# The first quarter of x and the first value unit in halves, fewer fillers, another order in attention

## The chip, the cores and the metric

The kernel runs on the eight cores of one Trainium2 chip, all with the same program. The metric is the device time in microseconds of the slowest core. Each core reads its own window of the input and the same weights from memory and writes 64 of the 512 output rows. There is no exchange between cores.

## The reference, cut to what matters

One decoder layer on x of 512 rows by 1024 columns, all in float32:

```python
proj = jnp.einsum('bsd,dn->bsn', x, w_in[l])
fq, fk, fv, ff, mq, mk, mv, lx, lg = jnp.split(proj, IN_SPLITS, axis=-1)
log_f = jax.nn.log_sigmoid((ff + b_fgate[l]).astype(jnp.float32))
y_fox = fox_attention(heads(fq, N_FOX), heads(fk, N_FOX), heads(fv, N_FOX), log_f)
y_moba = moba_attention(heads(mq, N_MOBA), heads(mk, N_MOBA), heads(mv, N_MOBA))
h_lru = rglru_branch(lx, conv_w[l], conv_b[l], w_rgate[l], b_rgate[l], w_igate[l], b_igate[l], lru_lambda[l])
y_lru = jax.nn.gelu(lg) * h_lru
y = headwise_rmsnorm(jnp.concatenate([y_fox, y_moba, y_lru], axis=-1), out_norm_g[l])
x = layer_norm(ALPHA * x + jnp.einsum('bsm,md->bsd', y, w_out[l]), ln1_g[l], ln1_b[l])
hid = jax.nn.silu(jnp.einsum('bsd,df->bsf', x, w_ffn_gate[l])) * jnp.einsum('bsd,df->bsf', x, w_ffn_up[l])
x = layer_norm(ALPHA * x + jnp.einsum('bsf,fd->bsd', hid, w_ffn_down[l]), ln2_g[l], ln2_b[l])
```

The fox group is causal softmax attention with six heads of 64 and a bias from the cumulative log of a forget gate. The moba group, six heads of 64, attends to its own block of 256 keys and to chosen earlier blocks; with 512 rows that is all earlier keys. The recurrent group has 256 channels: a convolution of width 4, two gates, and a linear recurrence over the rows.

## The kernel before

**Tiling.** Each core holds a window of x that ends with its own 64 rows, transposed to 1024 by 512: eight row tiles c of 128, brought in four units ("X", 0 to 3) of two tiles. The weights of the input projection come in units of up to 128 by 1024: "VM" (moba values and the forget gate's columns, two c per unit), "LX" (recurrent input), "K" 0 to 5 (keys of a pair of heads: 0 to 2 moba, 3 to 5 fox), "QG" (queries and the Gelu branch, own rows only), "VF" (fox values); then "O" for the output projection, "GU" and "DN" for the feed-forward part.

**Split products.** What needs the whole window is computed as three products in fp32r: ScalarE rounds a unit to its high part (x_high, high), VectorE subtracts it from the raw unit for the low part (x_low, low; for "VF" it is GpSimd), and TensorE adds hi x hi, hi x lo and lo x hi. Four slots of parts are used in turn.

**Queues.** Every engine has one hand-written order and waits on semaphores. SyncE issues all DMAs in the order of use. A raw slot is loaded again when its last reader is done; five more slots open with lru_done, sixteen with the use of the four VF units, seven with the last of the probabilities times values.

**TensorE's order.** A warm-up of 38 transposes of the identity (L1161), first_values(0) and (1) (L1018), lru_columns(0) and (1), values of VM 2 and 3 with four gate products, keys(0), the eight QG units into one bank, three c of keys(1). Then the rows of qg are transposed (L1184), which needs the copy that ScalarE made (L625), suffix_sums() for the forget gate (L1103), the rest of keys(1) around turn_sums(), score(0), and from there for each pair p: five c of keys(p + 2), transpose_p(p) (L1121), three c, score(p + 1) (L1094), probs_times_values(p), with mean_square(k) (L1144) between. Then the four units of fox values (L1062 to L1064), whose banks the mean squares share: values("VF", 0) waits for the last mean square that was issued to be read. Then the output projection, 38 fillers over the first layer norm, and the feed-forward part.

**The other two in attention.** For pair p, VectorE adds the mask and takes the row maximum (mask_scores, L778), ScalarE exponentiates (L560), VectorE normalises (L785), TensorE transposes, ScalarE copies (pt_copy). ScalarE also copies keys (k_high) and VectorE makes their low part (k_low). square(k), mean_square(k), rms(k) and norm(k) are the head-wise norm; NORMS lists the tiles of each k: three moba pairs, the two recurrent tiles together, then three fox pairs. VectorE computes the forget gate's log_sigmoid in short steps (L724 to L741, L865 to L873), the recurrence in recur(0) and recur(1) (L813), and q_lo (L888).

## Time and profile before

| | us |
|---|---|
| median of 3 runs (209.04 to 209.29) | 209.21 |
| the profiled execution | 209.88 |
| its spans, by core | 205.0, 208.2, 206.4, 206.5, 205.9, 207.5, 207.3, 206.0 |
| busy on core 1: TensorE products | 192.0 (92%) |
| weight loads of TensorE (beside the products) | 138.2 (66%) |
| VectorE, ScalarE, GpSimd | 75.1, 61.2, 14.1 |
| moved by DMA | 55.02 MB, 264 GB/s |

A span is the time from the first to the last instruction of a core. The page shows core 1, the slowest. Busy time of an engine is the sum of its instructions; the granted clock is the share of full speed that TensorE was given. A row's bracket says how long its engine was idle just before it and what ended that.

### The profile page before, as it was taken

Reading aid. Unit: us, or ns where it says so; the run is one execution under the profiler, and the core shown is the slowest. Engines: PE = TensorE matmul, PEld = TensorE weight load, DVE = VectorE, ACT = ScalarE, POOL = GpSimd, SP = SyncE. Lnnn points to the kernel's source line nnn. Section 1 sums busy time; section 2 is a strip of 40 time slices with the busy share of each in tenths; the row PEclk is TensorE's granted clock in tenths of the full one; section 3 lists DMA queues with packets and bytes.
Section 4 is the critical chain, followed back from the end, with each engine's and each line's share of the span. In section 5 each row is a group of like instructions: output and inputs, shape, how many; then the busy total and the mean of one; then the engine's idle time right before and its main releaser. Section 6 shows DMA issues by size and latency. Waiting matters only on the chain.

```text
span 208.2 us, 2817 instructions; the slowest of 8 cores (205.0 to 208.2 us)
## 1 busy us (share of the span) xinstructions
PE 192.0 (92%) x1117; PEld 138.2 (66%) x1117; DVE 75.1 (36%) x167; ACT 61.2 (29%) x109; POOL 14.1 (7%) x25
## 2 busy tenths in 40 slices
PE   6899999999869899998599999999999999999960
PEld 6798888773457688786499976487754646464410
DVE  0468892257996542350402011380210100101135
ACT  2556432279734546144302110340000000000020
POOL 7500000000000032031200000000000000000000
PEclk9999999999979999999669999999999999999998
DMA  5999999999999993209306999999999999999301
GB/s 147 252 328 299 355 318 343 340 317 297 292 301 348 357 329 134 101 6 295 102 3 206 320 253 342 341 339 341 320 357 342 315 273 314 268 405 367 155 0 50
DMA packets 16349, 55.02 MB, mean 264 GB/s; under 512 B 2000, under 2 KB 2256, under 8 KB 16336
## 3 DMA queue, kind: packets, MB, share of 16 engines
q1 hardware_dynamic: 16336, 54.84, 80.7%
q8 instruction: 9, 0.15, 0.3%
q14 instruction: 4, 0.03, 0.1%
HBM read 54.57 MB, written 0.26 MB: 263 GB/s over the span
## 4 chain that ended last, share of the span: by engine, by line
PE 61%; DMA 15%; DVE 10%; ACT 6%; issue 3%; SPq 3%; DVEq 0%; ACTq 0%
PE psum L1258 19%; PE psum L1077 13%; DMA raw<-in_w_k 8%; DMA raw<-in_w_lx 6%; PE psum L1062 3%; PE psum L1063 3%; PE psum L1003 3%; PE psum L1001 3%; PE psum L1002 3%; PE psum L1064 3%; SPq L449 3%; PE psum L1133 3%; PE psum L1011 2%; PE psum L1267 2%; ACT w_hi L530 1%
## 5 line engine op out<-in xcount | busy, mean ns | idle before, releaser
L1001 PE MATMUL psum<-x_hi,w_hi 128*128 128x512 f32 x64 | 27.1, 423 | 0.0
L1002 PE MATMUL psum<-x_lo,w_hi 128*128 128x512 f32 x64 | 26.1, 408 | 0.0
L1003 PE MATMUL psum<-x_hi,w_lo 128*128 128x512 f32 x64 | 25.9, 404 | 0.0
L1062 PE MATMUL psum<-w_hi,x_hi 128*128 128x384 f32 (+1 forms) x48 | 18.0, 374 | 2.5 <-ACT norms L583 2.5
L1258 PE MATMUL psum<-raw,x_t 128*64 128x256 f32 x168 | 19.5, 381 | 0.0
L695 ACT ACTIVATE silu<-psum 128x256 f32<-128x256 f32 (+1 forms) x6 | 2.2, 366 | 56.0 <-PE psum L1267 56.0
L530 ACT ACTIVATE w_hi<-raw 128x1024 fp32r<-128x1024 f32 (+2 forms) x16 | 15.2, 951 | 9.9 <-DMA raw<-in_w_k 5.3
L390 DVE TENSOR_TENSOR w_lo<-raw,w_hi 128x1024 fp32r<-128x1024 f32 (+1 forms) x12 | 13.6, 1137 | 10.1 <-ACT w_hi L530 9.9
L1063 PE MATMUL psum<-w_lo,x_hi 128*128 128x384 f32 (+1 forms) x48 | 17.3, 360 | 0.0
L1064 PE MATMUL psum<-w_hi,x_lo 128*128 128x384 f32 (+1 forms) x48 | 17.2, 358 | 0.0
L1258 PEld LDWEIGHTS psum<-raw,x_t 128*64 128x64 f32 x168 | 12.3, 137 | 6.5 <-issue 1.6
L1001 PEld LDWEIGHTS psum<-x_hi,w_hi 128*128 128x128 f32 x64 | 12.5, 195 | 3.9 <-issue 1.2
L1003 PEld LDWEIGHTS psum<-x_hi,w_lo 128*128 128x128 f32 x64 | 12.4, 194 | 3.0
L1002 PEld LDWEIGHTS psum<-x_lo,w_hi 128*128 128x128 f32 x64 | 12.3, 193 | 2.7 <-issue 0.2
L778 DVE CUSTOM_DVE_ANT_0 prob<-psum,kmask 128x512 f32<-128x512 f32 x6 | 4.2, 692 | 25.4 <-PE psum L1096 25.4
L974 DVE COPY gu_rows<-psum 128x512 f32<-128x512 f32 (+1 forms) x6 | 3.9, 647 | 25.9 <-PE psum L1258 25.9
L390 POOL TENSOR_TENSOR w_lo<-raw,w_hi 128x768 fp32r<-128x768 f32 x4 | 7.4, 1840 | 84.2 <-ACT w_hi L530 84.2
L1011 PE MATMUL psum<-ident 128*128 128x128 f32 x76 | 10.2, 302 | 1.9 <-POOL ident L495 1.9
L1062 PEld LDWEIGHTS psum<-w_hi,x_hi 128*128 128x128 f32 x48 | 9.9, 206 | 3.2 <-ACT norms L583 2.9
L982 DVE TENSOR_TENSOR hid<-psum,silu 128x256 f32<-128x256 f32 (+1 forms) x6 | 2.4, 402 | 25.8 <-ACT silu L695 25.8
L1011 PEld LDWEIGHTS psum<-ident 128*128 128x128 f32 x76 | 9.8, 158 | 2.8 <-POOL ident L495 1.9
L1063 PEld LDWEIGHTS psum<-w_lo,x_hi 128*128 128x128 f32 x48 | 9.9, 206 | 0.3 <-issue 0.2
(170 smaller groups left out, 270.1 us busy)
## 6 DMA issues: line engine op xcount, KB each, us to landing
raw<-in_w_gu SPq DMA_DIRECT2D x21, 512.0 KB, 17.7
raw<-in_w_qg SPq DMA_DIRECT2D x8, 512.0 KB, 17.2
raw<-in_w_o SPq DMA_DIRECT2D x8, 512.0 KB, 8.0
raw_late<-in_w_gu SPq DMA_DIRECT2D x7, 512.0 KB, 9.6
raw_more<-in_w_dn SPq DMA_DIRECT2D x7, 512.0 KB, 17.4
raw<-in_w_k SPq DMA_DIRECT2D x6, 512.0 KB, 17.4
raw_parts<-in_w_dn SPq DMA_DIRECT2D x6, 512.0 KB, 13.9
raw_last<-in_w_gu SPq DMA_DIRECT2D x6, 512.0 KB, 13.2
```

Of the source, the lines that this page charges most:

```text
L390: engine.tensor_tensor(part(w_lo, w), raw_of(split[w]), f32(part(w_hi, w)), ALU.subtract)\
L449: sp.dma_start(raw_of(u), u[2]).then_inc(raw_in[place[u[:2]]], 16)
L530: nc.scalar.activation(part(w_hi, w), raw_of(split[w]), ACT.Copy).then_inc(w_hi_done, 1)
L1001: nc.tensor.matmul(dst, part(w_hi, w)[:, at], x_hi[:, c, :], start=c == 0, stop=False)
L1002: nc.tensor.matmul(dst, part(w_hi, w)[:, at], x_lo[:, c, :], start=False, stop=False)
L1003: last = nc.tensor.matmul(dst, part(w_lo, w)[:, at], x_hi[:, c, :], start=False, stop=c == DC - 1)
L1011: nc.tensor.transpose(psum[:, B_T, 0:P], ident[:, :], ident[:, :])
L1062: nc.tensor.matmul(dst, x_hi[:, c, rows], part(w_hi, w)[:, at], start=c == 0, stop=False)
L1063: nc.tensor.matmul(dst, x_hi[:, c, rows], part(w_lo, w)[:, at], start=False, stop=False)
L1064: last = nc.tensor.matmul(dst, x_lo[:, c, rows], part(w_hi, w)[:, at], start=False, stop=c == DC - 1)
L1077: last = nc.tensor.matmul(psum[rows_of(h), bank, :], rows, halves[:, h], start=first, stop=last_one)
L1258: last = nc.tensor.matmul(psum[rows_of(h), B_GU + t % 2, side * FB:(side + 1) * FB], x1_t[:, c, :], tile[:, at:at + FB], start=c == 0, sto ...
```

## The change

The first X unit and the first VM unit are each loaded by two DMAs, half of the columns each, in the order x, values, x, values, and each half is rounded, subtracted and used by itself: first_values takes its three products for one c at a time. The fillers ahead of it go from 38 to 30. NORMS starts with the recurrent pair. On TensorE two c of keys(1), not three, stand before the transposes of qg; suffix_sums moves behind score(0) and three c of keys(2), turn_sums behind two c of keys(3), and mean_square(2) ahead of the last c of keys(5). ScalarE and VectorE change order to match: the Gelu follows q_hi at once, rms(3) comes ahead of exponentials(4), the ratio of the forget gate stands ahead of the decay's square, q_lo ahead of the last steps of the gate, mask_scores(0) ahead of the recurrences. No product, copy or subtraction is added but those of the halves.

```diff
@@ -374,6 +380,10 @@
         return buf[:, 2 * i:2 * i + 2, :].rearrange("p c n -> p (c n)")
+    def halves_of(ap):
+        n = ap.shape[-1] // 2
+        return ap[:, 0:n], ap[:, n:]
+
     def part(buf, w):
@@ -412,7 +422,7 @@
         return pts[:, p % 2 if p < MOBAP else p - 2, :, :]
-    NORMS = [(LT + p, 1) for p in range(MOBAP)] + [(0, LT)] + [(LT + p, 1) for p in range(MOBAP, PAIRS)]
+    NORMS = [(0, LT)] + [(LT + p, 1) for p in range(PAIRS)]
     norm_of = {i: k for k, (n, cnt) in enumerate(NORMS) for i in range(n, n + cnt)}
@@ -453,7 +463,13 @@
                     sp.dma_start(gb[rows_of(b), i, :], ln_d[2 * n + i, b].partition_broadcast(ROWS)).then_inc(gb_in, 16)
-        for u in loads:
+        x_0, v_0 = units[0], units[1]
+        first = [(u, *halves_of(raw_of(u)), *halves_of(u[2])) for u in (x_0, v_0)]
+        for (u, dst, _, src, _), landed in zip(first, (x_half_in, v_half_in)):
+            sp.dma_start(dst, src).then_inc(landed, 16)
+        for u, _, dst, _, src in first:
+            sp.dma_start(dst, src).then_inc(raw_in[place[u[:2]]], 16)
+        for u in loads[2:]:
             load(u)
@@ -584,9 +600,17 @@
             nc.scalar.activation(norms_of(n, cnt), norms_of(n, cnt), ACT.Exp, scale=-0.5).then_inc(rstd_done, 1)
-        for i in range(2):
-            x_high(i)
-            high("VM", i)
+        x_0, v_0 = units[0], units[1]
+        act.wait_ge(x_half_in, 16)
+        nc.scalar.activation(halves_of(x_unit(x_hi, 0))[0], halves_of(raw_of(x_0))[0], ACT.Copy).then_inc(x_half_hi, 1)
+        act.wait_ge(v_half_in, 16)
+        nc.scalar.activation(halves_of(part(w_hi, 0))[0], halves_of(raw_of(v_0))[0], ACT.Copy).then_inc(v_half_hi, 1)
+        wait_raw(act, x_0)
+        nc.scalar.activation(halves_of(x_unit(x_hi, 0))[1], halves_of(raw_of(x_0))[1], ACT.Copy).then_inc(x_hi_done, 1)
+        wait_raw(act, v_0)
+        nc.scalar.activation(halves_of(part(w_hi, 0))[1], halves_of(raw_of(v_0))[1], ACT.Copy).then_inc(w_hi_done, 1)
+        x_high(1)
+        high("VM", 1)
         for t in range(LT):
@@ -628,41 +652,41 @@
                                  scale=-SCALE).then_inc(q_hi_done, 1)
+        act.wait_ge(q_lo_done, 2)
+        nc.scalar.activation(gelu[:, :, :], own_cols(B_QT, DC)[:, PAIRS:, :], ACT.Gelu_apprx_tanh).then_inc(gelu_done, 1)
+        nc.scalar.preload_act_table_set("natural_log_exp_and_others")
+        exponentials(0)
+        k_high(1)
         act.wait_ge(sums_mm, 1)
         nc.scalar.activation(ff_sums.rearrange("p t h -> p (t h)"), psum[:, B_SUMS, 0:ST * NFOX], ACT.Copy)\
             .then_inc(sums_copied, 1)
-        act.wait_ge(q_lo_done, 2)
-        nc.scalar.activation(gelu[:, :, :], own_cols(B_QT, DC)[:, PAIRS:, :], ACT.Gelu_apprx_tanh).then_inc(gelu_done, 1)
-        nc.scalar.preload_act_table_set("natural_log_exp_and_others")
+        pt_copy(0)
+        high("K", 5)
+        square(0)
+        exponentials(1)
+        k_high(2)
         act.wait_ge(sums_turned, 1)
         nc.scalar.activation(decay[0:NFOX, :], psum[0:NFOX, B_DECAY, :], ACT.Copy).then_inc(decay_hi_done, 1)
-        exponentials(0)
-        k_high(1)
-        high("K", 5)
-        pt_copy(0)
         high("VF", 0)
-        exponentials(1)
-        k_high(2)
-        square(0)
         pt_copy(1)
+        square(1)
         rms(0)
-        high("VF", 1)
         exponentials(2)
         k_high(3)
-        square(1)
+        high("VF", 1)
         pt_copy(2)
+        square(2)
         rms(1)
-        high("VF", 2)
         exponentials(3)
         k_high(4)
-        square(2)
+        high("VF", 2)
+        square(3)
         pt_copy(3)
         rms(2)
-        square(3)
-        high("VF", 3)
+        rms(3)
         exponentials(4)
         k_high(5)
-        rms(3)
+        high("VF", 3)
         pt_copy(4)
@@ -812,9 +836,20 @@
             step(nc.vector.tensor_tensor_scan(xb[:, t, 0:S], a_t[:, t, :], th[:, t, :], 0.0, ALU.mult, ALU.add))
-        for i in range(2):
-            x_low(i)
-            low("VM", i)
+        def half_low(lo, u, hi, j):
+            return nc.vector.tensor_tensor(halves_of(lo)[j], halves_of(raw_of(u))[j], f32(halves_of(hi)[j]), ALU.subtract)
+
+        x_0, v_0 = units[0], units[1]
+        dve.wait_ge(x_half_hi, 1)
+        half_low(x_unit(x_lo, 0), x_0, x_unit(x_hi, 0), 0).then_inc(x_half_lo, 1)
+        dve.wait_ge(v_half_hi, 1)
+        half_low(part(w_lo, 0), v_0, part(w_hi, 0), 0).then_inc(v_half_lo, 1)
+        dve.wait_ge(x_hi_done, 1)
+        half_low(x_unit(x_lo, 0), x_0, x_unit(x_hi, 0), 1).then_inc(x_lo_done, 1)
+        dve.wait_ge(w_hi_done, 1)
+        half_low(part(w_lo, 0), v_0, part(w_hi, 0), 1).then_inc(w_lo_dve, 1)
+        x_low(1)
+        low("VM", 1)
         for t in range(LT):
@@ -852,6 +887,10 @@
         low("K", 3)
+        dve.wait_ge(ff_exp, 1)
+        dve.wait_ge(ff_read, 1)
+        step(nc.vector.tensor_scalar(ffz[:, 2, :], ffz[:, 0, :], 0.0, None, ALU.min))
+        log_ratio(lambda k: ffz[:, k, :])
         dve.wait_ge(decay_done, 2 * LT)
@@ -860,12 +899,14 @@
         k_low(0)
-        dve.wait_ge(ff_read, 1)
-        dve.wait_ge(ff_exp, 1)
-        step(nc.vector.tensor_scalar(ffz[:, 2, :], ffz[:, 0, :], 0.0, None, ALU.min))
-        log_ratio(lambda k: ffz[:, k, :])
         settled()
         minus_log_sigmoid(lambda k: ffz[:, k, :])
+
+        dve.wait_ge(q_hi_done, 2)
+        for h in range(2):
+            at = (own_head(h), slice(0, PAIRS), slice(h * ROWS, (h + 1) * ROWS))
+            nc.vector.scalar_tensor_tensor(q_lo[at], own_cols(B_QT, PAIRS)[own_head(h)], -SCALE, f32(q_hi[at]), ALU.mult,
+                                           ALU.subtract).then_inc(q_lo_done, 1)
         following = ffcols[1]
@@ -878,31 +919,25 @@
         settled()
+        dve.wait_ge(kmask_in, 16)
+        mask_scores(0)
         recur(0)
+        normalise(0)
+        k_low(1)
         recur(1)
-        low("K", 4)
-
-        dve.wait_ge(q_hi_done, 2)
-        for h in range(2):
-            at = (own_head(h), slice(0, PAIRS), slice(h * ROWS, (h + 1) * ROWS))
-            nc.vector.scalar_tensor_tensor(q_lo[at], own_cols(B_QT, PAIRS)[own_head(h)], -SCALE, f32(q_hi[at]), ALU.mult,
-                                           ALU.subtract).then_inc(q_lo_done, 1)
         settled()
...
             nc.vector.tensor_tensor(y[:, t, :], xb[:, t, S - ROWS:S], gelu[:, t, :], ALU.mult).then_inc(lru_done, 1)
-        dve.wait_ge(kmask_in, 16)
-        dve.wait_ge(decay_hi_done, 1)
-        nc.vector.tensor_tensor(decay[ROWS // 2:ROWS // 2 + NFOX, :], psum[0:NFOX, B_DECAY, :], f32(decay[0:NFOX, :]),
-                                ALU.subtract).then_inc(decay_lo_done, 1)
-        mask_scores(0)
-        normalise(0)
-        k_low(1)
-        low("K", 5)
+        low("K", 4)
         mask_scores(1)
...
         k_low(2)
+        dve.wait_ge(decay_hi_done, 1)
+        nc.vector.tensor_tensor(decay[ROWS // 2:ROWS // 2 + NFOX, :], psum[0:NFOX, B_DECAY, :], f32(decay[0:NFOX, :]),
+                                ALU.subtract).then_inc(decay_lo_done, 1)
+        low("K", 5)
         mask_scores(2)
@@ -1019,21 +1054,34 @@
             w = split_number["VM", i]
-            def product(x, w_part, first, last_one):
-                for j in range(2):
-                    c = 2 * i + j
-                    for t in range(ST):
-                        ins = nc.tensor.matmul(psum[:, B_V + t, 0:VMCOLS], x[:, c, t * P:(t + 1) * P],
-                                               part(w_part, w)[:, j * VMCOLS:(j + 1) * VMCOLS], start=first and c == 0,
-                                               stop=last_one and c == DC - 1)
+            def product(x, w_part, j, first, last_one):
+                c = 2 * i + j
+                for t in range(ST):
+                    ins = nc.tensor.matmul(psum[:, B_V + t, 0:VMCOLS], x[:, c, t * P:(t + 1) * P],
+                                           part(w_part, w)[:, j * VMCOLS:(j + 1) * VMCOLS], start=first and c == 0,
+                                           stop=last_one and c == DC - 1)
                 return ins
-            pe.wait_ge(w_hi_done, w + 1)
-            product(x_hi, w_hi, True, False)
-            pe.wait_ge(x_lo_done, i + 1)
-            product(x_lo, w_hi, False, False)
-            ready("VM", i)
-            product(x_hi, w_lo, False, True).then_inc(unit_used, 1)
+            for j in range(2):
+                first_half = i == 0 and j == 0
+                if first_half:
+                    pe.wait_ge(x_half_hi, 1)
+                    pe.wait_ge(v_half_hi, 1)
+                else:
+                    pe.wait_ge(x_hi_done, i + 1)
+                    pe.wait_ge(w_hi_done, w + 1)
+                product(x_hi, w_hi, j, True, False)
+                if first_half:
+                    pe.wait_ge(x_half_lo, 1)
+                else:
+                    pe.wait_ge(x_lo_done, i + 1)
+                product(x_lo, w_hi, j, False, False)
+                if first_half:
+                    pe.wait_ge(v_half_lo, 1)
+                else:
+                    ready("VM", i)
+                last = product(x_hi, w_lo, j, False, True)
+            last.then_inc(unit_used, 1)
         def keys(p, cs=range(DC)):
@@ -1158,7 +1206,7 @@
         pe.wait_ge(ident_made, 1)
-        warm_up(38)
+        warm_up(30)
         first_values(0)
@@ -1175,7 +1223,7 @@
             rows_times("QG", c, own[:, c, :], B_QG, c == 0, c == DC - 1)
-        keys(1, range(0, 3))
+        keys(1, range(0, 2))
         pe.wait_ge(qg_copied, 1)
@@ -1183,17 +1231,18 @@
         last.then_inc(q_turned, 1)
+        keys(1, range(2, DC))
+        score(0)
+        keys(2, range(0, 3))
         suffix_sums()
-        keys(1, range(3, 7))
-        turn_sums()
-        keys(1, range(7, DC))
-        score(0)
-        keys(2, range(0, 5))
+        keys(2, range(3, 5))
         transpose_p(0)
...
         probs_times_values(0)
-        keys(3, range(0, 5))
+        keys(3, range(0, 2))
+        turn_sums()
+        keys(3, range(2, 5))
         transpose_p(1)
@@ -1207,8 +1256,8 @@
         transpose_p(3)
+        mean_square(2)
         keys(5, range(5, DC))
-        mean_square(2)
         mean_square(3)
```

## Rows read from the trace of the kernel before

**Rows 1.** Spans and mean granted clock of the cores

```profile
core 1: 208.2 us, clock 0.971
...
core 6: 207.3 us, clock 0.985
```

**Rows 2.** Waits of TensorE on core 1: us in total, times, longest

```profile
PE psum L1062 <- ACT norms L583: 2.5, 1, 2.5
PE psum L1103 <- DVE ffz L873: 2.4, 1, 2.4
...
PE psum L1144 <- ACT norms L578: 0.9, 1, 0.9
...
PE psum L1121 <- DVE prob L785: 0.5, 1, 0.5
```

**Rows 3.** The same view of core 6

```profile
PE psum L1103 <- DVE ffz L873: 1.8, 1, 1.8
PE psum L1094 <- issue: 1.0, 1, 1.0
...
PE psum L1121 <- DVE prob L785: 0.8, 1, 0.8
```

**Rows 4.** Stretches of core 1: length, busy PE, PEld, DVE, ACT, POOL, clock, DMA share, GB/s

```profile
59.40:63.10 3.70, 3.70 (x11) 2.91 (x11) 3.67 (x4) 1.47 (x2) 0.00 (x0) 0.54 1.01 286
...
101.80:108.90 7.10, 7.08 (x27) 7.05 (x28) 1.13 (x4) 0.31 (x1) 0.00 (x0) 0.60 0.15 57
110.10:123.50 13.40, 13.40 (x81) 13.03 (x79) 1.35 (x4) 1.41 (x3) 0.00 (x0) 1.00 0.90 280
...
196.70:201.40 4.70, 4.69 (x22) 1.26 (x18) 0.29 (x1) 1.56 (x2) 0.00 (x0) 1.00 0.00 0
```

**Rows 5.** Stretches of core 6, same columns

```profile
56.50:66.00 9.50, 6.65 (x35) 4.96 (x34) 8.04 (x20) 3.77 (x6) 0.00 (x0) 1.00 0.96 315
...
102.00:109.00 7.00, 7.00 (x30) 6.55 (x31) 1.07 (x4) 0.82 (x2) 0.00 (x0) 0.76 0.13 51
```

**Rows 6.** Timeline of the opening: start, us, engine, line, idle before

```profile
1.95 5.87 PE L1011 MATMUL psum<-ident 128*128 128x128 f32 x38 [1.95 <-POOL ident L495]
...
8.63 1.70 PE L1026 MATMUL psum<-w_hi,x_hi 128*128 128x390 f32 x8 [0.81 <-ACT w_hi L530]
...
16.01 1.23 DVE L390 TENSOR_TENSOR w_lo<-raw,w_hi 128x1024 fp32r<-128x1024 f32 x1 [0.23 <-ACT w_hi L530]
...
17.38 0.47 PE L1001 MATMUL psum<-x_hi,w_hi 128*128 128x512 f32 x1
```

**Rows 7.** The page's slices of 5.2 us: busy tenths of DMA

```profile
DMA  5999999999999993209306999999999999999301
```

**Rows 8.** The page's DMA queues: packets, MB, share of 16 engines

```profile
q1 hardware_dynamic: 16336, 54.84, 80.7%
```

**Rows 9.** Timeline of ScalarE on core 1

```profile
41.46 1.06 ACT L530 ACTIVATE w_hi<-raw 128x1024 fp32r<-128x1024 f32 x1 [1.12 <-DMA raw<-in_w_k]
...
55.22 0.58 ACT L625 ACTIVATE qg<-psum 128x512 f32<-128x512 f32 x1
```

**Rows 10.** Timeline of TensorE on core 1

```profile
55.85 0.66 PE L1184 MATMUL psum<-ident,qg 128*128 128x128 f32 x4
```

**Rows 11.** Timeline of ScalarE on core 6

```profile
55.36 0.58 ACT L625 ACTIVATE qg<-psum 128x512 f32<-128x512 f32 x1
```

**Rows 12.** Timeline of TensorE on core 6

```profile
56.65 0.60 PE L1184 MATMUL psum<-ident,qg 128*128 128x128 f32 x4
```

**Rows 13.** Timeline of VectorE on core 1

```profile
63.35 1.14 DVE L888 SCALAR_TENSOR_TENSOR q_lo<-psum,q_hi 64x384 fp32r<-64x384 f32 x2
...
73.33 0.69 DVE L778 CUSTOM_DVE_ANT_0 prob<-psum,kmask 128x512 f32<-128x512 f32 x1 [1.58 <-PE psum L1096]
...
75.19 0.57 DVE L785 TENSOR_SCALAR prob<-prob,rinv 128x512 f32<-128x512 f32 x1
```

**Rows 14.** Timeline of GpSimd on core 1

```profile
98.30 1.82 POOL L390 TENSOR_TENSOR w_lo<-raw,w_hi 128x768 fp32r<-128x768 f32 x1 [6.77 <-ACT w_hi L530]
```

6 lines of the change are left out of this document (added).

## The prediction

> **What bounds the kernel now.** I read the spans of the cores first, then for core 1 and core 6 the waits of TensorE, then tables of busy time by stretch, then the timelines around each wait. The slowest core is core 1 with 208.2 us; core 6 has 207.3 [rows 1]. The same execution counts 209.88 us, so 1.7 us lie around the span, and it stands 0.67 us above the 209.21 us median of the runs. TensorE is busy almost throughout, so the end is set by its work, its waits, and the stretches in which its clock is granted at the lower of its two levels (1.2 instead of 2.4 GHz). On core 1 the waits that are not the start are 2.4 us before the suffix sums (L1103, released by the last step of the forget gate's logarithm), 0.5 us before the first transposed probabilities (L1121), 0.9 us before a mean square (L1144) and 2.5 us before the first fox value tile (L1062) [rows 2]. Core 6 has 1.8 us at L1103, then 1.0 us at the first score (L1094) and 0.8 us at L1121 [rows 3], and the same 0.9 and 2.5 later. Two low stretches follow the waits of core 1: 3.70 us at a granted 0.54 and 7.10 us at 0.60, each right behind an idle gap of over 2 us; core 6 has only the second, 7.00 us at 0.76 [rows 4, 5].
>
> **The opening (halves, 30 fillers).** Before, TensorE runs 38 fillers for 5.87 us, to 7.8, and waits 0.81 us more for the first value unit's high part; the first product starts at 8.63 [rows 6]. A filler is 0.154 us in the mean, so 30 of them take 4.6 us and end near 6.6 to 7.0, and the first half of the value unit should be rounded by then, as the whole one is done at 8.6. So the first product starts some 1.7 us sooner. That gain has nowhere to go. The two first value units run without a gap from 8.63, and lru_columns(0) starts at 17.38; but the low part of the first recurrent weight runs from 16.01 for 1.23 us, to 17.24 [rows 6]. TensorE was only 0.1 us late for it, so a start 1.7 us sooner becomes two short gaps (before the second value unit, and before 17.24), worth 0.1 us at the end. ScalarE and VectorE get two instructions more each; they wait for transfers there, so I cost them at nothing; if that cover were gone it would be some 0.2 us each.
>
> The halves move the same bytes in 256 packets more. DMA is saturated from 5 us to about 75 us (nines in the page's slices) [rows 7], so any added DMA time delays every later weight. From below it is nothing, as the bytes are the same; from above it is a whole mean packet each: 16336 packets took 80.7% of 16 engines over 208.2 us, 0.165 us each [rows 8], and 256 of them on 16 engines are 2.6 us. A half packet carries half the bytes, so I take a value near the low end, 0.3 us.
>
> **Where a delay or a gain of the opening arrives.** The transfer of the third key weight is rounded at 41.46, after ScalarE waited 1.12 us for DMA [rows 9]. From it VectorE and ScalarE run a chain (gate pre-activation, gates, decay, square root) to the copy of qg at 55.22, done at 55.80, and TensorE transposes qg at 55.85 [rows 9, 10]. So on core 1 this point hangs on DMA, not on TensorE. Before, nine matmuls of keys(1) stood ahead of the transposes, after it six: TensorE arrives 0.7 us earlier plus what the opening gave, at 54.85 or so, and finds qg not copied. A new wait of about 0.85 us appears on core 1, and the 0.3 us of added DMA time come on top. On core 6 the transposes start at 56.65, 0.7 us behind the end of its copy [rows 11, 12], so the shorter lead costs nothing there and the 0.3 us count alone. Of the forget gate's steps the part up to the ratio now stands ahead of the squared decay, in VectorE's 1.4 us gap before it, and the q_lo subtraction (1.14 us [rows 13]) ahead of the last sums.
>
> **Attention.** (a) suffix_sums moves behind score(0) and three groups of keys(2). Its inputs are ready near 59.5 (q_lo costs VectorE 1.14 us, the earlier ratio gives back 1.0), and TensorE reaches it near 63.9: the 2.4 us wait is gone, and so, without the idle gap, is the low stretch behind it, (1 - 0.54) x 3.70 = 1.7 us. turn_sums moves to keys(3); its reader is score(3), 13 us later. (b) score(0) comes 5.4 us after the transposes start; q_lo is ready 2.8 us after them, so the 1.0 us of core 6 goes. (c) From the end of a score to the end of its normalised probabilities VectorE and ScalarE need 2.5 us (mask from 73.33, product done at 75.76 [rows 13]); recur(0) beside the exponential adds 0.3. TensorE now has 4.0 us of other work between score(0) and transpose_p(0), so the 0.5 (0.8) us go. The mask stands ahead of both recurrences; those are needed for norm 0 alone, which has 10 us. ScalarE's wait for q_lo ahead of the Gelu ends near 58.8, and the table for the exponential is in by 60.4, ahead of the mask's end at 62.2. (d) With the recurrent pair as norm 0, the fourth mean square reads a square made one head pair earlier and mean_square(3) stands behind three groups of keys(5): 2.1 us cover ScalarE's copy, logarithm and read of norm 2 (1.1 us), so 0.9 us go. (e) rms(3) now runs ahead of exponentials(4), while score(4) runs on TensorE (1.3 us); values of fox no longer wait behind the mask, the exponential and a key copy: 2.5 us go, and with the gap the low stretch. Its price by counts on core 1: 27 matmul groups in 7.10 us, against 81 in 13.40 us at full clock, 0.165 each: 7.10 - 4.5 = 2.6 us; on core 6 (1 - 0.76) x 7.00 = 1.7 us [rows 4, 5].
> What is next late there: score(5) needs the key copy behind exponentials(4); it is ready some 3.2 us after score(4) (the 2.5 us of (c) and a 0.7 us subtraction), TensorE comes after 4.5 (24 groups and the transposes). VF 3 is rounded later on ScalarE, and GpSimd's 1.8 us subtraction (98.30 before [rows 14]) then ends near 99.5; TensorE wants it near 109.
>
> **Sum.** Core 1: 2.4 + 1.7 + 0.5 + 0.9 + 2.5 + 2.6 = 10.6 gained, 0.85 + 0.3 given back: 208.2 - 9.45 = 198.75. Core 6: 1.8 + 1.0 + 0.8 + 0.9 + 2.5 + 1.7 = 8.7 gained, 0.3 given back: 207.3 - 8.4 = 198.9. Core 6 becomes the slowest. The slowest span falls by 9.3 us: 200.6 for the profiled execution, and **199.9 us** against the median.
>
> **The weights of the feed-forward part.** They stream from the first free slot, after VF 0 is used (108.9), until 196.7; TensorE's last product ends at 201.4, and DMA does nothing from 196.70 on [rows 4]. Their start moves with TensorE, but the slot of VF 3 comes free only near 99.5, where VF 0's would be free near 98.7, and one more load stands in the burst: the stream shifts by about 8.7 and carries 1.4 more. It also had starved stretches behind the restart that close. With about 4 us of slack at the end it needs a shift of only 5.5, so I cost it at nothing.
>
> **Rivals.** (1) *The clock falls in the new gaps.* The opening now has two gaps of up to 1 us and core 1 one of 0.85 + 0.3 before the transposes. For it: both low stretches of core 1 came behind gaps. Against: those were 2.4 and 2.5 us, and core 6 kept full clock behind 1.8 and 1.0 us. One low stretch costs 1.7: **201.6**. (2) *Packets cost as packets*, the upper bound above, 2.6 us instead of 0.3: **202.2**. By the Trainium skill (DMA: Bandwidth & Descriptors, section Anatomy of one DMA) each DMA has a fixed part of about 2 us, and its Bandwidth section wants transfers of 1 MiB or more; if the two added DMAs paid that in series, 4 us, it would be 203.6. Against both stands that DMA runs without a break with many transfers outstanding [rows 7]. (3) *A wait comes back in attention*, for instance score(5) for its key copy or the fox values for a late norm: 1 us and a low stretch of 1.7: **202.6**. (4) *The feed-forward stream ends the kernel*, its shift only 5 us and its last tile on the path: **202**. (5) *The fillers no longer carry the clock up*: TensorE enters the opening at the lower level and stays there. At 0.46 us lost per us it takes more than 20 us of it, all from 7 to 28 us, to eat 9.3 us: **209.8**, and slower beyond that. Against: the products take over from the fillers almost at once. (6) *The added halves do what they are for*, the first recurrent weight being earlier on most cores: **198.6**.
>
> **How the numbers follow.** Forecast 0.64, (1) 0.12, (2) 0.07, (3) 0.06, (4) 0.05, (5) 0.03, (6) 0.03. Range 198.4 to 202.4: it holds the forecast with its own spread of 1 us and the first two rivals. Within 0.2% is about what the measurement can tell from no change; 0.96 faster, 0.02 same, 0.02 slower.
>
> **What the profile after would show.** No wait over 0.3 us at L1103, L1121, L1144 or L1062 (their lines after); a granted 1.0 from 57 to 110 us; a wait of about 1 us for the copy of qg on core 1; lru_columns(0) not before 17.2; the key weights landing within 0.5 us of before; DMA done before TensorE's end. A low stretch anywhere but at the very start, or qg copied later by over 1 us, would prove the sum wrong.

## The result, and the profile after

The changed kernel takes **0.9594 of the time before, with a 95% interval of 0.949 to 0.9699**; on 209.21 us that is 200.7 us (198.5 to 202.9). In some executions of any kernel, and in nearly all on one of the chips used below (B), the cores of one die show a lower granted clock than the others and take longer; the times here are of executions without this, and on B the two dies are given separately as well. Two executions of the changed kernel count so, with 199.92 and 202.05 us. In the second one core 2 took 200.3 us and no other more than 197.7; it was not profiled, so why is open. The forecast was 199.9 us, range 198.4 to 202.4. The profiled execution took 199.92 us against 209.88 us before, 9.96 us less; the slowest span fell from 208.2 to 198.1.

The spans and granted clocks of the cores after, which answer to [rows 1]:

```profile
core 0: 198.1 us, clock 0.988
core 1: 196.7 us, clock 0.992
...
core 6: 196.5 us, clock 0.994
core 7: 196.1 us, clock 0.993
```

All cores now lie within 2.0 us, at 0.988 to 0.994. The slowest is core 0, which the prediction did not look at; core 1, the slowest before, is 2.0 us better than its predicted 198.75.

The waits of TensorE after (line, releaser, us in total, times, longest), on core 0:

```profile
PE psum L1046 <- POOL ident L511: 1.9, 1, 1.9
PE psum L1036 <- DVE w_lo L400: 1.1, 1, 1.1
PE psum L1232 <- ACT qg L649: 0.4, 1, 0.4
PE psum L1125 <- DMA raw_more<-in_w_dn: 0.3, 1, 0.3
PE psum L1307 <- ACT x_t L712: 0.2, 1, 0.2
```

and on core 1:

```profile
PE psum L1036 <- DVE w_lo L400: 1.4, 1, 1.4
PE psum L1060 <- ACT w_hi L546: 0.2, 1, 0.2
```

The waits for the forget gate, the first score, the first probabilities, the norm and the fox values of [rows 2, 3] are gone on every core. Three new ones stand there: L1036 is lru_columns(0) waiting for the low part of the first recurrent weight (before, TensorE came 0.1 us after that part was ready), L1232 is the transposes of qg waiting for its copy, and L1125 is the last down projection waiting for its weights. One wait is not new and only changes its core: the recurrence's gates wait for the convolution, 1.0 us on core 3 and 0.4 on core 2 here, 1.0 us on core 6 before.

Busy time of the engines on core 1 after, by stretch (the columns behind the engines are the granted clock, the DMA share and GB/s), against [rows 4]:

```profile
52.00:59.00 7.00, 7.00 (x33) 4.73 (x30) 5.44 (x20) 5.30 (x8) 0.00 (x0) 1.00 1.00 311
59.00:66.00 7.00, 7.00 (x36) 5.77 (x35) 6.06 (x11) 3.10 (x7) 0.00 (x0) 1.00 1.00 309
...
98.00:110.00 12.00, 12.00 (x69) 11.72 (x69) 1.40 (x5) 1.80 (x4) 0.00 (x0) 1.00 0.93 258
184.00:192.00 8.00, 5.95 (x30) 1.73 (x26) 2.59 (x7) 1.56 (x2) 0.00 (x0) 1.00 0.07 28
```

TensorE is busy for the whole of each stretch shown up to 110 us, and the granted clock is 1.00 where it was 0.54 and 0.60. The page of core 0 shows what has come near instead (its granted clock and DMA slices, in 40 parts of the span, and its load queue), against [rows 7, 8]:

```profile
PEclk9999999999999999999999999999999999999995
DMA  5999999999999899806598999999999999999501
...
q1 hardware_dynamic: 16624, 54.84, 87.4%
```

DMA was busy 80.7% of 208.2 us, 168 us, and is now busy 87.4% of 198.1 us, 173 us. The same bytes stand under a shorter kernel, and the last loads end nearer to its end. Core 0 shows it, in the timeline of TensorE (start, us, line, operands, count; in brackets the idle time before):

```profile
184.29 1.89 PE L1125 MATMUL psum<-raw_more,hid 128*64 128x512 f32 x8
186.11 0.44 PE L1316 MATMUL psum<-ident,gu_rows 128*128 128x128 f32 x2
186.58 2.24 PE L1125 MATMUL psum<-raw_parts,hid 128*64 128x512 f32 x8
189.07 2.26 PE L1125 MATMUL psum<-raw_more,hid 128*64 128x512 f32 x8 [0.25 <-DMA raw_more<-in_w_dn]
```

On core 1 the same last two groups are:

```profile
186.30 1.94 PE L1125 MATMUL psum<-raw_parts,hid 128*64 128x512 f32 x8
188.06 1.89 PE L1125 MATMUL psum<-raw_more,hid 128*64 128x512 f32 x8
```

The last group ends at 191.33 on core 0 and at 189.95 on core 1. Core 0 was 0.2 us late at 184.3, so the short waits spread over the last two groups cost it about 1.2 us. That is most of the 1.4 us by which it is the slower of the two. The same figure comes from the start of the last score to the start of the last down product: 92.4 us on core 0 and 91.2 on each of the other seven.

### The profile page after: what moved, and what is told of

The parts are those of the page before. It is cut to its first block, busy times and chain, and to the rows that moved or that the text cites. A ratio compares the mean times of both kernels' runs of the same rounds, so it can differ in the third digit from the quotient of the medians.

```text
span 198.1 us, 2812 instructions; the slowest of 8 cores (196.1 to 198.1 us)
## 1 busy us (share of the span) xinstructions
PE 187.1 (94%) x1109; PEld 133.7 (67%) x1109; DVE 79.6 (40%) x169; ACT 61.5 (31%) x111; POOL 15.1 (8%) x25
## 2 busy tenths in 40 slices
DMA packets 16636, 55.00 MB, mean 278 GB/s; under 512 B 2032, under 2 KB 2544, under 8 KB 16624
## 3 DMA queue, kind: packets, MB, share of 16 engines
q1 hardware_dynamic: 16624, 54.84, 87.4%
## 4 chain that ended last, share of the span: by engine, by line
PE 59%; DMA 24%; DVE 4%; ACT 4%; SPq 4%; issue 3%; DVEq 0%
PE psum L1307 15%; DMA raw_more<-in_w_dn 10%; PE psum L1125 10%; DMA raw<-in_w_k 9%; DMA raw<-in_w_lx 6%; PE psum L1036 5%; PE psum L1038 4%; PE psum L1037 4%; PE psum L1181 3%; PE psum L1112 3%; PE psum L1111 3%; PE psum L1110 3%; SPq L459 3%; PE psum L1046 2%; ACT w_hi L546 2%
## 5 line engine op out<-in xcount | busy, mean ns | idle before, releaser
L1036 PE MATMUL psum<-x_hi,w_hi 128*128 128x512 f32 x64 | 26.7, 418 | 1.1 <-DVE w_lo L400 1.1
L1037 PE MATMUL psum<-x_lo,w_hi 128*128 128x512 f32 x64 | 25.3, 395 | 0.0
L1110 PE MATMUL psum<-w_hi,x_hi 128*128 128x384 f32 (+1 forms) x48 | 16.7, 349 | 0.0
L400 DVE TENSOR_TENSOR w_lo<-raw,w_hi 128x1024 fp32r<-128x1024 f32 (+1 forms) x11 | 12.7, 1154 | 9.7 <-ACT w_hi L546 9.6
L546 ACT ACTIVATE w_hi<-raw 128x1024 fp32r<-128x1024 f32 (+2 forms) x15 | 14.4, 958 | 7.1 <-PE psum L1112 3.5
L1111 PE MATMUL psum<-w_lo,x_hi 128*128 128x384 f32 (+1 forms) x48 | 16.3, 339 | 0.0
L1112 PE MATMUL psum<-w_hi,x_lo 128*128 128x384 f32 (+1 forms) x48 | 16.3, 339 | 0.0
L1036 PEld LDWEIGHTS psum<-x_hi,w_hi 128*128 128x128 f32 x64 | 12.0, 188 | 4.8 <-issue 2.4
L400 POOL TENSOR_TENSOR w_lo<-raw,w_hi 128x768 fp32r<-128x768 f32 x4 | 8.4, 2112 | 81.3 <-ACT w_hi L546 81.3
L1046 PEld LDWEIGHTS psum<-ident 128*128 128x128 f32 x68 | 9.1, 162 | 2.8 <-POOL ident L511 1.9
L1111 PEld LDWEIGHTS psum<-w_lo,x_hi 128*128 128x128 f32 x48 | 9.0, 188 | 0.4 <-issue 0.2
L1110 PEld LDWEIGHTS psum<-w_hi,x_hi 128*128 128x128 f32 x48 | 9.0, 188 | 0.4 <-issue 0.2
```

Of the source, the lines that this page charges most:

```text
L400: engine.tensor_tensor(part(w_lo, w), raw_of(split[w]), f32(part(w_hi, w)), ALU.subtract)\
L546: nc.scalar.activation(part(w_hi, w), raw_of(split[w]), ACT.Copy).then_inc(w_hi_done, 1)
L1036: nc.tensor.matmul(dst, part(w_hi, w)[:, at], x_hi[:, c, :], start=c == 0, stop=False)
L1037: nc.tensor.matmul(dst, part(w_hi, w)[:, at], x_lo[:, c, :], start=False, stop=False)
L1046: nc.tensor.transpose(psum[:, B_T, 0:P], ident[:, :], ident[:, :])
L1110: nc.tensor.matmul(dst, x_hi[:, c, rows], part(w_hi, w)[:, at], start=c == 0, stop=False)
```

## The experiments

They ran on three other chips, called A, B and C here. On A and B the records show stretches at a granted 0.81 in every kernel, the kernel before included, and the times are longer: it took 215.43 us (214.38 to 216.97) on A, and on B 216.41 us in the median of seven runs (215.83 to 217.06) and 214.28 us in the profiled one. On C it took 208.97 to 210.00 us, as at first. The kernel after did not run on A.

### The parts one at a time, chip A

**The opening alone.** The kernel before with the two halves, their waits and products as in the diff, and

```diff
-        warm_up(38)
+        warm_up(30)
```

> The kernel before with the opening alone (halves of X 0 and VM 0, 30 fillers). My theory: the first product starts 1.5 to 2 us sooner, lru_columns(0) still starts at 16.4 to 17.6 behind the low part of LX 0, the waits of attention stay, and the time stays within 0.3% of before (208.8 to 209.8 us). Rival, the opening carries through: 207.5 us or less. Rival, the added packets delay the key weights: above 210.5 us.

Measured: 1.0044 of before, 1.0009 to 1.0080, some 0.9 us longer. The waits of core 0:

```profile
PE psum L1110 <- ACT norms L599: 2.5, 1, 2.5
...
PE psum L1036 <- DVE w_lo L400: 0.6, 1, 0.6
```

The earlier start ends at the wait for the recurrent weight, and the waits behind it stay. So the opening gains nothing, as forecast; it costs 0.2 to 1.7 us, where I had costed it at 0.2. The 0.44% lie outside the 0.3% expected, and the interval does not shut out the second rival, whose bound of 210.5 us is 0.6%. By the rates of DMA, the packets' bandwidth is not what it costs. From 5 to 30 us on core 0 of this kernel, and then of the kernel with the attention orders alone (the fourth experiment), which has no halves, the rows are:

```profile
5.00:30.00 25.00, 24.20 (x121) 21.38 (x121) 17.62 (x38) 12.83 (x18) 2.47 (x5) 1.00 1.00 312
```

```profile
5.00:30.00 25.00, 25.00 (x133) 22.55 (x133) 18.66 (x38) 12.82 (x16) 3.58 (x5) 1.00 0.98 305
```

312 GB/s with the halves, 305 without. Where the 0.9 us go I cannot say from these rows; the lower end of the interval is no more than the forecast.

**Attention alone.** The kernel after with the old opening.

> The kernel after with the opening undone (whole loads, 38 fillers), attention reordered. My theory: all of the gain is here, 199.9 to 201.0 us, ratio to before 0.955 to 0.961. Rival, the opening is worth 1 us or more: 201.5 us or more.

Measured: 0.9694 (0.9660 to 0.9727), 6.6 us less than 215.43. This is a miss: 0.955 to 0.961 was expected, and as it is written the rival's bound of 201.5 us is 0.963. But the opening alone gained nothing on this chip, so it can't be the missing part. On B, which has the same stretches at 0.81, the whole change came to 0.968 by the medians. So the gain is in attention, and the nearer ratio goes with the chip; the kernel after beside it on A, which would show it, was not run.

**The two norms alone.** From the kernel before:

```diff
-    NORMS = [(LT + p, 1) for p in range(MOBAP)] + [(0, LT)] + [(LT + p, 1) for p in range(MOBAP, PAIRS)]
+    NORMS = [(0, LT)] + [(LT + p, 1) for p in range(PAIRS)]
...
         exponentials(2)
         k_high(3)
-        square(1)
...
-        high("VF", 3)
+        rms(3)
         exponentials(4)
         k_high(5)
-        rms(3)
+        high("VF", 3)
...
-        keys(5, range(5, DC))
         mean_square(2)
+        keys(5, range(5, DC))
         mean_square(3)
```

> The kernel before with only the norms moved (recurrent pair as norm 0, mean_square(2) ahead of the last keys(5), rms(3) ahead of exponentials(4)). My theory: the 0.9 us before a mean square and the 2.5 us before the fox values go on every core, and with them the low stretch behind, 1.7 to 2.6 us: 203.2 to 204.2 us. Rival, the low stretch has another cause and stays: 205.8 us.

Measured: 0.9801 (0.9770 to 0.9832), 4.3 us less. The waits of core 0, the norms' two (2.5 and 0.9 us) being gone and the early ones there still:

```profile
PE psum L1103 <- DVE ffz L873: 1.0, 1, 1.0
...
PE psum L1121 <- DVE prob L785: 0.3, 1, 0.3
```

and the stretch behind the fox values, at full clock without a gap:

```profile
92.00:105.00 13.00, 13.00 (x70) 11.39 (x69) 4.91 (x11) 5.08 (x12) 1.90 (x1) 1.00 0.49 172
```

The mechanism is the one forecast, and the rival's low stretch is gone. By the kernel's time its size is smaller: 0.9 + 2.5 + 1.7 = 5.1 us by core 6's count, 6.0 by core 1's, against 4.3 (3.6 to 5.0). In TensorE's timeline it is not smaller. From the start of the third score to the start of the last, where the two norms act, this kernel takes 23.0 us on all eight cores; the kernel with the opening alone, on the same chip and with the old norms, takes 28.3 to 29.4, 28.7 in the mean. That is 5.7 us. The 4.3 compare the slowest core of each execution; in the mean over all cores and executions the spans fell by 4.9 us.

**The other orders of attention alone.** The rest of the diff in attention: the forget gate's steps, the suffix sums and the first score, with the norms and the opening as before.

```diff
+        keys(1, range(2, DC))
+        score(0)
+        keys(2, range(0, 3))
         suffix_sums()
-        keys(1, range(3, 7))
-        turn_sums()
-        keys(1, range(7, DC))
-        score(0)
-        keys(2, range(0, 5))
+        keys(2, range(3, 5))
         transpose_p(0)
```

> The kernel before with the rest of attention's new order (suffix_sums and turn_sums later, q_lo and the mask earlier, two c of keys(1) ahead of the transposes), norms as before. My theory: 3.2 to 4.0 us less, 205.2 to 206.0 us, and the wait of 2.5 us before the fox values with its low stretch stays. Rival, these stalls only move to the next wait: 208 us or more.

Measured: 0.9955 (0.9917 to 0.9993), 1.0 us less. A miss, though the three waits were gone on all cores. The slowest cores gave a reason. Core 7 of this execution, busy times in the stretch ahead of the transposes, and the transposes themselves:

```profile
16.00:58.00 42.00, 41.81 (x174) 29.86 (x173) 29.20 (x63) 23.10 (x32) 0.00 (x0) 0.89 0.95 303
```

```profile
58.60 0.69 PE L1188 MATMUL psum<-ident,qg 128*128 128x128 f32 x4
```

Core 0 reached them at 55.49, and had waited 0.98 us for the copy. Core 7 had been at a granted 0.89 from 16 to 58 us, where core 0 was at 1.00 from 16 to 54, and came 3.1 us later. The forget gate's chain hangs on DMA, VectorE and ScalarE, which do not slow down with TensorE (VectorE's subtraction of 1024 columns takes 1.15 us on a core at 0.92 and on one at 0.99); so where TensorE is late by itself it has little left to wait for.

Two things on this chip bear it out. In the kernel with the opening alone, cores 6 and 7 reach the transposes at 58.8 and 59.0 us and have no wait for the forget gate at all, while cores 1 and 2 reach them at 55.3 and 55.4 and wait 2.3 us. From the transposes to the third score, into which 0.7 us of keys moved, the kernel with the gate orders takes 21.6 us on cores 1 and 2 instead of 25.6 and 24.3, and 20.3 and 20.1 on cores 6 and 7 instead of 20.7 and 19.7. And in the mean of the executions the spans of cores 0 to 5 fell by 2.5 us, those of cores 6 and 7, the slowest on this chip, by 0.7. The same kernel then ran on chip C.

> The kernel before with the orders of the attention part changed as in the diff, but the two norms left in their old places and the old opening: the same kernel as in the fourth experiment, now on another chip. First theory (its 1.0 us there, against 3.2 to 4 expected, came from slowest cores whose TensorE arrived at the transposes 3 us late at a granted clock of 0.81, so that the chain of DMA and copies no longer kept it waiting): where the slowest cores reach the first transposes at about 55 us, the kernel gains 2.5 to 4 us on the kernel before; where they reach them at 58 us, 0.5 to 1.5. Rival (the waits removed are mostly refilled by the next: the waits for the norms, left in place, take the early gain): 0.5 to 1.5 us in either case, and the wait for the fox values grows beyond 2.5 us.

Measured on C: 0.9802 (0.9722 to 0.9882), 4.1 us less; 205.06 and 205.92 us against 208.97 to 210.00 us. Seven of its cores reach the transposes at 54.17 to 55.59 us, and from there to the third score all eight take 20.0 to 20.1 us, where the kernel before on the first chip took 23.3 to 24.4. The first theory holds: the orders are worth 2.5 to 5.8 us where TensorE is at full clock, and little where it is late. The rival does not: the wait for the fox values is 2.5 us as before. The waits of core 1, the slowest there at 204.2 us:

```profile
PE psum L1066 <- ACT norms L587: 2.5, 1, 2.5
...
PE psum L1188 <- ACT qg L629: 1.8, 1, 1.8
PE psum L1148 <- ACT norms L582: 0.9, 1, 0.9
```

Here is the new wait that the prediction put at 0.85 us on core 1, at 1.8 us; it puts that core at the transposes at 57.18.

### The idle gap and the clock, chip B

**The kernel before, profiled on this chip.**

> The kernel before itself, unchanged, for a profile on the same chip as the runs beside it. Expected: the waits at L1103, L1121, L1144 and L1062 of rows 2 and 3 again, and a low stretch behind the last of them on every core.

Measured: the 2.5 us wait for the fox values and a low stretch on every core (core 0's waits there are 2.5 for the fox values and 1.5 for the forget gate). Core 7, the slowest at 212.6 us, has no wait for the forget gate at all:

```profile
PE psum L1062 <- ACT norms L583: 2.5, 1, 2.5
PE psum L1011 <- POOL ident L495: 1.9, 1, 1.9
PE psum L1144 <- ACT norms L578: 0.9, 1, 0.9
PE psum L1121 <- DVE prob L785: 0.2, 1, 0.2
```

This bears on the miss above: on a core that is slowed down, the wait that the gate orders take away is not there to begin with.

**The kernel before with the gap filled.** 21 fillers stand in TensorE's 2.5 us wait ahead of the fox values; the wait itself stays.

```diff
+        pe.wait_ge(pt_done, 4)
+        warm_up(21)
```

> The kernel before with 21 filler transposes between score(4) and the wait of the first fox values: the wait of 2.5 us stays, but TensorE is busy in it. My theory (the idle gap calls the low stretch): the granted clock stays at 1.0 from 98 to 110 us and the time falls by 1.5 to 2.6 us with no other wait changed. Rival (the stretch comes from the light work around it, or from something else): the low stretch stays and the time is that of before within 0.3 us.

Measured: 214.70 us (214.07 to 215.56) against 216.41 us (215.83 to 217.06), 1.7 us less by the medians, though TensorE does 2.45 us more of empty work; cores 0 to 3 are 2.0 us shorter in the mean, cores 4 to 7 1.7 us. But the profiled execution of the kernel before, 214.28 us, lies within the filled kernel's range, so the times alone are not enough. The traces are. Core 0, the kernel before on this chip and then the filled one:

```profile
97.00:105.00 8.00, 5.53 (x23) 5.09 (x22) 2.53 (x8) 1.86 (x5) 1.31 (x1) 0.79 0.22 68
```

```profile
97.00:105.00 8.00, 7.61 (x47) 6.83 (x48) 2.54 (x8) 2.75 (x7) 1.83 (x1) 1.00 0.42 108
```

It is 1.00 in that stretch on all eight cores of the filled kernel, and 0.58 to 0.90 before. The first product of the fox values starts 2.9 us after the last one of the score ahead of it in both; from there to the last score the kernel before takes 6.5 to 8.0 us, 7.0 in the mean of its cores, and the filled one 5.2 on every core. So the gap is the cause of the low stretch, and the clock's share of this term is 1.3 to 2.8 us by core, 1.7 in the mean. The prediction had 1.7 for core 6 and 2.6 for core 1; on the first chip the same piece took 6.8 and 7.8 us on them, which is 1.6 and 2.6 more than 5.2.

**The kernel after beside it.**

> The kernel after itself, unchanged. Expected: ratio to before as on the first chip, 0.95 to 0.97; no low stretch (granted 0.5) between 50 and 110 us on any core. If this chip also grants 0.81 in some stretches, both kernels pay it, and the ratio is nearer to 0.97.

Measured: 209.59 us (209.09 to 210.13), 6.8 us less than before; 0.968 by the medians. Cores 0 to 3 are 9.1 us shorter in the mean (210.9 to 201.8), cores 4 to 7, which spend more time at 0.81, 7.1 us (213.8 to 206.6). No core has a granted 0.5 between 50 and 110 us.

**The new waits of the kernel after taken away.** The first recurrent weight is loaded and rounded ahead of the third quarter of x, and the roundings of K 1 to K 3 stand behind the gates and decays, out of the way of the qg chain.

```diff
-    for t in range(LT):
-        units += [("X", 2 + t, x_t[2 + t], D), ("LX", t, w_lx[t], D)]
+    units += [("LX", 0, w_lx[0], D), ("X", 2, x_t[2], D), ("X", 3, x_t[3], D), ("LX", 1, w_lx[1], D)]
...
-        high("K", 1)
-        high("K", 2)
```

> The kernel after with two more moves: LX 0 is loaded, rounded and subtracted ahead of X 2, and the rounding and subtraction of K 1 to K 3 stand behind the gates and the decays instead of ahead of them, so that the copy of qg no longer hangs on the DMA of K 2. My theory: lru_columns(0) starts 1 us sooner, the wait for qg is gone, TensorE reaches the feed-forward part 1 to 1.8 us sooner than after, and the weight stream gives part of that back at the end: 0.3 to 1.3 us less than after. Rival (TensorE's opening is not what bounds, the stream is): within 0.3 us of after.

Measured: 209.01 us (208.96 to 210.06), against the kernel after's 209.59 (209.09 to 210.13). Five of the six times lie below all nine of the kernel after, by little, and the mean span of the eight cores is the same, 204.2 us. So there is at most a small gain, and neither the theory (0.3 to 1.3 us) nor the rival (within 0.3) is settled. The first recurrent product comes 0.9 us sooner in the mean, and the waits aimed at are gone on every core, but on core 1:

```profile
PE psum L1206 <- DVE xc L782: 1.0, 1, 1.0
PE psum L1061 <- ACT w_hi L545: 0.3, 1, 0.3
```

TensorE comes earlier to the recurrence's gates (L1206) and waits there for the convolution: a third wait behind the two, about as long. Five of the eight cores have it, with 0.6 to 1.7 us.

### Fillers and the weight stream, chip C

**The kernel after itself.**

> The changed kernel itself, as the measure for the kernels beside it in this call. By its first measurement it takes 0.959 of the kernel before; by the second chip, where 216.41 us stood against 209.59 us, 0.968. Expected 0.959 to 0.970, and in its profile no wait of TensorE over 0.5 us apart from the opening and, on a core or two, the last multiplications of the down projection.

Measured: 199.91 us (one run) against 208.97 to 210.00 us, 0.952 to 0.957, a little more than the 0.959 to 0.970 expected. In its profiled execution the six cores that stood at full clock until the last products had spans of 196.2, 196.2, 197.1, 197.4, 197.5 and 197.8 us, mean 197.0. Cores 2, 4 and 5 had a wait that I had not expected, 1.0, 1.0 and 1.5 us for the convolution.

**Two fillers.**

```diff
-        warm_up(30)
+        warm_up(2)
```

> The changed kernel with 2 fillers in place of 30. First theory (fillers carry the granted clock over the opening and do nothing else): without them TensorE has done next to nothing before its first product at about 7 us, the granted clock falls to 0.5 behind it as it does in the kernel before at its idle places (0.54 and 0.60 of the stretches shown there), and the kernel is 1.5 to 4 us longer than the changed kernel, or about 10 us if no product after it brings the clock back for long. Rival (the 30 fillers are idle weight, since the first products follow closely enough): within 0.4 us of the changed kernel, and the granted clock is not lower than in it anywhere behind 12 us.

Measured: 0.9544 of before (0.9479 to 0.9610), with 199.90, 200.26 and 200.84 us. The timeline of core 0 in the opening:

```profile
7.51 1.64 PE L1060 MATMUL psum<-w_hi,x_hi 128*128 128x390 f32 x4 [4.87 <-ACT w_hi L607]
8.94 1.50 PE L1060 MATMUL psum<-w_hi,x_lo 128*128 128x390 f32 x4
10.24 1.04 PE L1060 MATMUL psum<-w_lo,x_hi 128*128 128x390 f32 x4
11.12 0.86 PE L1060 MATMUL psum<-w_hi,x_hi 128*128 128x390 f32 x4
...
17.46 0.40 PE L1036 MATMUL psum<-x_hi,w_hi 128*128 128x512 f32 x1
```

and the kernel after, core 0, first run:

```profile
6.89 0.97 PE L1060 MATMUL psum<-w_hi,x_hi 128*128 128x390 f32 x4
7.69 0.88 PE L1060 MATMUL psum<-w_hi,x_lo 128*128 128x390 f32 x4
...
17.14 0.47 PE L1036 MATMUL psum<-x_hi,w_hi 128*128 128x512 f32 x1 [1.10 <-DVE w_lo L400]
```

Neither theory is right as written. Without fillers the products do start slow, four in 1.43 us (7.51 to 8.94) against 0.80 us, and stay so until 10.6 us: with fillers full pace comes 4 us sooner in the mean of the cores. But the products reach full pace by themselves. The first three groups of four cost 1.4 us more than at full pace (0.72 each) and begin 0.6 us later; the waits that the kernel after has there take up most of both: the first recurrent product starts at 17.46 instead of 17.14. Core 7 came to full pace later, at 13.2 us. It reached that product at 18.90 and ended at 198.8 us where most cores ended between 195.8 and 197.0; 0.9 us of that is the weight stream, below. Core 6, which started it at 17.18, ended at 198.9 all the same, having waited 1.65 us for the convolution. By the times of the kernel no cost of the missing fillers can be told.

**A lighter weight stream.** In the kernel after, eight loads of the gate and up weights bring half their rows:

```diff
+            if u[0] == "GU" and 32 <= u[1] < 40:
+                sp.dma_start(raw_of(u)[0:P // 2], u[2][0:P // 2]).then_inc(raw_in[place[u[:2]]], 16)
+            else:
+                sp.dma_start(raw_of(u), u[2]).then_inc(raw_in[place[u[:2]]], 16)
```

> The changed kernel with the eight loads GU 32 to GU 39 of the gate and up weights bringing the first 64 of their 128 partitions only (2.1 of 55.0 MB left out, so the products that use these weights come out otherwise; the number and the shapes of TensorE's products stay). First theory (the weight stream, costed at nothing in the prediction, now holds the slowest core's last multiplications, and little): everything queued behind lands about 6 us earlier (2.1 MB at 330 GB/s), the wait for the last down weights and the long multiplications there on core 0 go, core 0 gains 0.5 to 1.5 us and comes down to the level of the others, the kernel's time falls by 0.3 to 1 us. Rival A (the stream ends the kernel on every core, which is where the rest of the gain would lie): 3 us or more. Rival B (TensorE alone sets the end, core 0's tail is chance): within 0.2 us of the changed kernel and core 0 still the slowest.

Measured: no time of the whole kernel that can be set beside the others; in the profiled execution cores 4 and 5 took 208.5 and 207.6 us at a granted 0.93. The other six had 195.9, 196.5, 196.7, 196.5, 197.0 and 196.3 us, mean 196.5 against 197.0 for the kernel after beside it, the longest 197.0 against 197.8. None of its cores has a wait for down weights.
The stream does not end the kernel on every core: rival A falls. On core 0 the wait for down weights was absent in the kernel after beside it too (it had 196.2 us there), and with two fillers it fell on core 7, at 0.3 us. From the last score to the last down product core 7 with two fillers took 92.2 us, like core 0 of the first profile, and every other core at full clock 91.2, with the lighter stream and without. So the stream holds a core back in some executions and not in others, by about 1 us when it does. The 0.5 us between the two means is one execution each and decides nothing between the first theory and rival B.

## Why the prediction was right, and where not

- **The attention waits and the two low stretches**, the bulk of the sum, went as forecast. On C the gate orders gave 4.1 us (2.5 to 5.8), where core 6's sum had 1.8 + 1.0 + 0.8 = 3.6 and core 1's 2.4 + 1.7 + 0.5 - 0.85 = 3.75. The norms gave 4.3 us of the kernel's time on A, where the sum had 5.1 and 6.0. But from the third score to the last, where this term lies, core 1 went from 29.4 to 23.0 us and core 6 from 28.4 to 23.0 on the first chip, 6.4 and 5.4 us: by that measure the term was a little small.
- **The start of the opening** was right: first product forecast some 1.7 us sooner, measured 8.63 to 6.89 us, and it ends at the wait for the recurrent weight. "lru_columns(0) not before 17.2" held on cores 1 and 5 (17.60 and 17.97); the other six began it between 16.44 and 17.14 us. The step took the weight's arrival on one core of one execution for that of all.
- **The opening's price** was forecast at 0.2 us net and measured at 0.2 to 1.7 on A; on the first chip the opening was not tried alone. There the transposes began at 55.44 us before and 54.99 after in the mean of the eight cores, with 0.7 us less work ahead of them, so some 0.25 us were lost, as forecast. The halves came with 288 packets more (16624 against 16336 [rows 8]), where the prediction had 256. The 0.3 us for packets rested on the same rate of DMA with and without, and 312 and 305 GB/s agree with it. That the whole bound of 2.6 us would fall due (rival 2, 202.2) is excluded by 1.0080. Its other number, 203.6 us, came from the Trainium skill (DMA: Bandwidth & Descriptors, sections Anatomy of one DMA and Bandwidth): two fixed parts of about 2 us paid in series. It is excluded by the same interval, on A. The first of these sections describes transfers that GpSimd issues, and the loads here are issued by SyncE, so it bears on them only in part.
- **The wait for the copy of qg** was placed on core 1 with 0.85 us, and it was not there. The copy began at 54.11 us instead of 55.22 [rows 9], and the transposes at 55.06 found it done. It was 0.4 us on core 0 and 0.5 on core 6 in the same execution, and 1.8 us on core 1 in the experiment on C. Over the eight cores the copy began at 53.1 to 55.4 us before and at 53.7 to 55.1 after, with means of 54.08 and 54.23, so core 1's 55.22 was a late value of that one execution. The mechanism is real; its size and its core change from run to run.
- **What cores 1 and 6 gained**, by three places in TensorE's timeline before and after (start of the transposes of qg, of the last head pair's score, of the last group of down products, us):

| | transposes | last score | last group |
|---|---|---|---|
| core 1 | 55.85 to 55.06 | 109.63 to 98.12 | 199.50 to 188.06 |
| core 6 | 56.65 to 54.85 | 108.75 to 97.95 | 198.63 to 187.90 |

  Between the first two places core 1 gained 10.7 us and core 6 9.0, though 0.7 us of keys moved into this stretch; on equal work that is 11.4 and 9.7, against 10.6 and 8.7 in the sum. So **the sums 10.6 and 8.7** were each too small by about 1 us. Most of it lies in how a wait was priced. The idle time in a row begins at the end of the product before, but in full flow a product starts before the last one ends: these take 0.39 us and start 0.23 us apart. Core 1 before:

```profile
98.96 0.39 PE L1096 MATMUL psum<-k_hi,q_lo 128*128 128x512 f32 x1
101.82 0.69 PE L1062 MATMUL psum<-w_hi,x_hi 128*128 128x384 f32 x1 [2.47 <-ACT norms L583]
```

  From start to start these are 2.86 us instead of 0.23, a loss of 2.63 where the row says 2.47. Taken so, the four waits of core 1 cost 6.9 to 7.0 us and not 6.3, and the five of core 6 7.8 to 7.9 and not 7.0. Ahead of the transposes core 1 gained 0.1 and core 6 1.1 us on equal work, where the forecast had a loss of 0.85 + 0.3 - 0.1 and of 0.2; core 6's gain is its 1.0 us wait for the convolution, which happened not to come again. Behind the last score nothing was gained or lost on either (89.9 us before and after on core 1). So they ended at 196.7 and 196.5 instead of 198.75 and 198.9.
- **"Core 6 becomes the slowest"** failed, and so did **"so I cost it at nothing"** for the feed-forward stream: core 0 was the slowest, and about 1.2 us of its time came from the last down weights. The forecast of the slowest span, 198.9, came near the measured 198.1 partly by luck, because the errors have opposite signs: the two cores summed gained 2 us more, and the slowest was held up by what was left out. The measured 200.7 us is 0.8 above the forecast, with an interval wide enough to hold it. Rival 4 (202, the stream on the path) had the right place with too high a price.
- **The clock in the new gaps** (rival 1): no granted value under 1.00 in the middle of any core after, with gaps of 1.1 and 1.4 us in it. The argument against this rival was that core 6 kept full clock behind 1.8 us. Core 2 of the same execution did not. Cores 2 and 6 before, each just behind a wait of 1.8 us (58.06 and 59.10):

```profile
59.00:64.00 5.00, 5.00 (x18) 3.62 (x18) 4.53 (x6) 1.54 (x3) 0.00 (x0) 0.66 0.99 355
```

```profile
59.00:64.00 5.00, 4.62 (x23) 3.45 (x23) 4.97 (x5) 1.48 (x2) 0.00 (x0) 1.00 0.97 319
```

  In the norms' experiment a wait of 1.3 us on core 2 had a low stretch behind it too. So gaps of this size were nearer to a low stretch than the prediction took them to be. **Fillers** (rival 5, 209.8): the changed kernel does not need even these 30; with two, TensorE did enter the opening at the lower level, as this rival has it, but it did not stay there (full pace from 10.6 us on core 0).

## What to carry to other kernels

Sum up the waits of the slowest core with the low-clock stretch that each one trails behind it, and test the pair by filling the gap: here 2.45 us of empty products took the low stretch away on all eight cores and 1.7 us from the piece behind the gap. Price a wait from start to start of the products around it; the idle time in a row is 0.15 to 0.2 us short. When a chain led by DMA feeds TensorE, the size of a wait of about 1 us is a matter of which core and which run; take it from several cores before putting it into a sum, and expect the edit to be worth less where TensorE is slowed down. After 10 us are taken out of a kernel whose transfers stay the same, look again at the last loads, since slack counted before the change is what the change uses up.
